# The low part of a merged branch sum formed by GpSimd instead of VectorE

## What was changed

The subtraction that forms `yy_lo` moves from VectorE's instruction stream to GpSimd's. For unit c - 1 it stands behind the two additions of unit c, and for the last unit of a group behind that of the unit before. Its wait for the rounded high part and the semaphore it signals stay as they were.

```
 # VectorE
-            def ylow(g, c):
-                dve.wait_ge(s_yh, KT * g + c + 1)
-                dve.tensor_tensor(yy_lo[:, c], ya[:, c % 2], yy_hi[:, c].bitcast(F32),
-                                  ALU.subtract).then_inc(s_yl, 1)
...
-                    if c:
-                        ylow(g, c - 1)
                     if c < KT - 1:
                         pieces(("E1", which), c - c_from, c_to - c_from)
                 if c_to == KT:
-                    ylow(g, KT - 1)
                     pieces(("E1", which), c_to - c_from - 1, c_to - c_from)
...
 # GpSimd
                         pool.tensor_tensor(ya[:, c % 2], ya[:, c % 2], yb[:, b - 1], ALU.add).then_inc(s_ya, 1)
+                    if c:
+                        ylow(g, c - 1)
+                if c_to == KT:
+                    ylow(g, KT - 1)
+
+            def ylow(g, c):
+                pool.wait_ge(s_yh, KT * g + c + 1)
+                pool.tensor_tensor(yy_lo[:, c], ya[:, c % 2], yy_hi[:, c].bitcast(F32),
+                                   ALU.subtract).then_inc(s_yl, 1)
```

## The computation

```
y = (g_f * y_f + g_p * y_p + g_m * y_m) @ w_out      # y_f, y_p, y_m = mixer output @ w_proj
x = x + gate1 * rms_norm(y, norm_g[1])
h = rms_norm(x, norm_g[2]) * (1 + scale2) + shift2
x = x + gate2 * rms_norm((silu(a) * b) @ w_ffn_out)  # a, b = split(h @ w_ffn_in)
```

## The kernel as it stood

| measure | value |
|---|---|
| median of three runs | 1938.36 us (1938.07 to 1941.24) |
| the profiled execution | 1944.64 us, span 1943.1 us |
| TensorE (PE) matmul | 1840.8 us, 95% of the span |
| VectorE (DVE) | 852.1 us, 44% |
| ScalarE (ACT) | 713.7 us, 37% |
| GpSimd (POOL) | 224.0 us, 12% |
| the additions, L2102 | 53.0 us, 48 of 1104 ns |
| the subtraction, L1814 | 24, 558 to 1136 ns, median 1114, from 858.0 to 1048.7 us |

### Its profile

One profiled execution on the slowest core, in us unless ns is written; L12 is line 12 of the kernel. 1 busy time (PEld: TensorE's weight loads), 2 busy tenths in 40 slices (PEclk: granted clock), 3 DMA queues, 4 the chain that ended last, 5 costly groups with the idle time before them and its releaser, 6 DMA issues.

```text
span 1943.1 us, 28168 instructions
## 1 busy us (share of the span) xinstructions
PE 1840.8 (95%) x10615; PEld 1778.5 (92%) x10615; DVE 852.1 (44%) x1290; ACT 713.7 (37%) x1085; POOL 224.0 (12%) x305
## 2 busy tenths in 40 slices
PE   6799999999999999689898999999999999999995
PEld 4599999989999999679788999999999999999994
DVE  6410102333344344266978564444554444643333
ACT  2321213232222222145564545444445444433331
POOL 0400001312122222332412000000000000000000
PEclk9899999999999999789999999999999999999997
DMA  5555446654455544877563443344443444444430
GB/s 213 211 207 171 141 146 214 222 167 139 133 167 167 166 166 139 221 281 243 160 201 119 140 130 121 128 135 136 130 152 122 127 141 134 127 151 129 130 120 33
DMA packets 94406, 305.06 MB, mean 157 GB/s; under 512 B 11119, under 2 KB 25378, under 8 KB 94192
## 3 DMA queue, kind: packets, MB, share of 16 engines
q1 hardware_dynamic: 52816, 191.80, 30.3%
q0 software_dynamic: 19664, 64.89, 10.8%
q10 hardware_dynamic: 21840, 47.19, 6.9%
HBM read 253.72 MB, written 50.11 MB: 156 GB/s over the span
## 4 chain that ended last, share of the span: by engine, by line
PE 84%; DVE 6%; DMA 5%; ACT 2%; issue 1%; POOL 1%; SPq 0%; ACTq 0%; DVEq 0%; POOLq 0%
PE bank L484 26%; PE bank L486 25%; PE bank L485 25%; DMA raw<-in_w_stream 1%; DVE y L1545 1%; PE bank L628 1%; DMA hf_sb<-h_scratch 1%; DVE w_lo L1466 1%; DMA o_sb<-z_scratch 1%; PE bank L865 1%; PE bank L868 1%; PE bank L657 1%; PE bank L875 1%; PE bank L883 1%; DVE yy_lo L1814 1%
## 5 line engine op out<-in xcount | busy, mean ns | idle before, releaser
L484 PE MATMUL bank<-h_hi,w_hi 128*128 128x384 f32 x2136 | 737.1, 345 | 9.9 <-DVE h_lo L1932 7.3
L485 PE MATMUL bank<-h_lo,w_hi 128*128 128x384 f32 x2136 | 724.9, 339 | 0.0
L486 PE MATMUL bank<-h_hi,w_lo 128*128 128x384 f32 x2136 | 724.5, 339 | 0.0
L1466 DVE TENSOR_TENSOR w_lo<-raw,w_hi 128x1024 fp32r<-128x1024 f32 x306 | 380.5, 1245 | 538.8 <-ACT w_hi L1082 536.2
L1082 ACT CAST w_hi<-raw 128x1024 fp32r<-128x1024 f32 x306 | 320.3, 1048 | 521.0 <-PE bank L486 386.2
L484 PEld LDWEIGHTS bank<-h_hi,w_hi 128*128 128x128 f32 x2136 | 405.5, 190 | 26.8 <-ACT z_st L1158 10.1
L485 PEld LDWEIGHTS bank<-h_lo,w_hi 128*128 128x128 f32 x2136 | 405.3, 190 | 0.8
L486 PEld LDWEIGHTS bank<-h_hi,w_lo 128*128 128x128 f32 x2136 | 404.7, 189 | 0.0
L1158 ACT ACTIVATE z_st<-bank 128x384 f32<-128x384 f32 x132 | 64.3, 490 | 341.4 <-PE bank L486 341.3
L486 PE MATMUL bank<-f_hi,w_lo 128*128 128x384 f32 x528 | 177.4, 336 | 0.0
L484 PE MATMUL bank<-f_hi,w_hi 128*128 128x384 f32 x528 | 177.4, 336 | 0.0
(11 more groups left out here) (241 smaller groups left out, 1787.7 us busy)
## 6 DMA issues: line engine op xcount, KB each, us to landing
raw<-in_w_stream SPq DMA_DIRECT2D x297, 512.0 KB, 3.6
z_scratch<-z_st ACTq DMA_DIRECT2D x44, 576.0 KB, 3.1
raw<-in_w_ada SPq DMA_DIRECT2D x48, 512.0 KB, 5.7
mg<-z_scratch ACTq DMA_DIRECT2D x24, 576.0 KB, 5.3
zt<-z_scratch POOLq DMA_DIRECT2D x27, 256.0 KB, 3.7
x_scratch<-xT POOLq DMA_DIRECT2D x8, 576.0 KB, 13.4
raw<-in_k_dft SPq DMA_DIRECT2D x9, 512.0 KB, 3.5
kv_scratch<-kv_st POOLq DMA_DIRECT2D x9, 512.0 KB, 4.7
```

Source lines behind the costliest of these rows:

```text
L484: pe.matmul(out, a_hi, b_hi, start=start, stop=False)
L485: pe.matmul(out, a_hi, b_lo, start=False, stop=False)
L486: return pe.matmul(out, a_lo, b_hi, start=False, stop=stop)
L1466: dve.tensor_tensor(w_lo[:, slot], raw[:, slot], w_hi[:, slot].bitcast(F32), ALU.subtract).then_inc(s_wlo, 1)
```

## A guess before measuring

VectorE was taken to bound the kernel in units with a residual update. About +2 us there, +3 in the first group and +1 at the group ends gave about +6, so 1944.4 us, range 1937.0 to 1950.5.

## Timing with the edit

Change in run time: +0.56%.

The change made the kernel slower: 1949.49 us, median of five runs (1946.72 to 1952.82), against 1938.36 us; ratio 1.0056, 95% interval 1.0041 to 1.0070. A second measurement, 12 runs beside 17 of before, gave 1945.65 against 1939.95 us, ratio 1.0027, interval 1.0012 to 1.0041.

The account below looks back on a forecast made before the run.

Parts of the forecast that it names:

- The ring: First token group: VectorE may overwrite a sum buffer only after GpSimd's third operation; 5.2 us a unit, where GpSimd's cycle was 4.40.
- the double PSUM banks: First token group: the banks absorb perhaps 3 of 5.6 us lost over seven units, so about +3 us.
- the residual-update units: Some thirteen units: VectorE's saved work and its waits for GpSimd nearly cancel, 0 to +0.3 us each, about +2.
- The ends of the groups: Three ends: two successive GpSimd subtractions cost about +1 us each where TensorE waits, partly repaid by VectorE, +1 in all.
- The way to the other side: GpSimd's third operation slips between VectorE's PSUM reads: thirteen units keep 0.6 us each, first group hidden, 1931 us; faster 0.13.

## Looking back

### Why the prediction was right in direction, and which step failed

The forecast was slower, by 6 us to 1944.4, within 1937.0 to 1950.5. The measured loss was 11.1 us in the first measurement and 5.7 in the second.

The main cause: GpSimd's third operation, the subtraction it was given, closes a ring through the two sum buffers (`ya`), which bounds the first token group. VectorE may overwrite a buffer only when that operation is done. VectorE waited 1.99 us in each of its steady units for the low part, the cycle (one unit to the next) rose from 4.40 to 5.17 us, and the group, from its first rounded sum to the last copy of its product with `w_out`, from 56.9 to 62.3 us. With GpSimd doing the subtraction in this group alone, the group took 62.27 us and the kernel 1.0026 times the time of before; with three sum buffers and all of the subtractions on GpSimd the group took 56.80 us and the kernel 1.0008 times that time, which can't be told from before.

- The ring was forecast at 5.2 us a unit, from two additions of 1.03 and 1.80 us and a third operation of 1.1. It measured 5.17, with 1.01, 1.81 and 0.99 in the chain of waits. That step held.
- The step that failed was that the double PSUM banks (two sets that alternate) would absorb about 3 of 5.6 us (seven units of 0.8), leaving 3. They absorbed none of the rise over the old cycle: the first group lost 5.4 us. Of these 4.6 had come by the time of the last rounding of a sum (28.87 us after the first one before, 33.49 after), the rest at the group's end. The slack had been used already: in a second trace of the kernel before, TensorE waited 1.7 us in this group. At the old cycle of 4.40 us VectorE was behind TensorE's 24 products, which set a cycle of 4.16 us once a third buffer freed VectorE. The last sum was then rounded 26.83 us after the first one instead of 28.87, and yet the group took 56.8 us with either: these 2 us were hidden, and what came on top was lost in full.
- In the residual-update units gain and loss were forecast to cancel, 0 to +0.3 us each. The cycle went from 5.50 to 5.67 us, +0.17. VectorE was rid of a subtraction that cost 1.03 us beside an addition, and the scaling took 1.11 instead of 1.37 us, but the next operations waited in its place: the residual sum `xT` took 1.25 instead of 0.62 us and the weight split 2.04 instead of 1.22. The Trainium skill, in "SBUF — State Buffer", section "Who interferes with whom", says that a VectorE instruction with two SBUF inputs contends with a GpSimd instruction that reads SBUF, through an exclusive lock, and that one with at most one SBUF input, outside certain modes, does not contend. This trace agrees: the multiplies that read one operand from PSUM stayed at 547 ns, while the scaling, `xT` and the split took 0.56, 0.63 and 0.82 us more beside GpSimd's operations than alone.
- The ends of the groups, where two subtractions follow one another on GpSimd, were forecast at +1 us each, mostly paid back, +1 in all, and with the units above at about +3 us. The cost was there: in the second group TensorE could start 2.60 us after the last addition (969.85 to 972.45), against 1.18 before (963.66 to 964.84). A return of 0.4 us shows too: VectorE's last weight split follows the last addition by 4.08 instead of 4.48 us (973.93 - 969.85, 968.14 - 963.66). Of whole stretches, the end of the first group lost 0.8 us. The second group took 80.30 to 80.90 us with GpSimd and 79.35 to 81.39 with VectorE, no difference that can be told. The third took 94.6 us on the mean of four traces with GpSimd and 93.4 of three with VectorE, +1.2, and one of the four took no longer than before (93.6). So the step was too dear by about 1 us, and with the ring's error the other way (3 forecast, 4.6 measured) the sum came to 6 us, beside 6.6 in the traces: that the two are so close is in part luck.
- The clock leaves the second group uncertain by about 1 us. The granted clock there was 0.96 in the two longer traces with VectorE (81.39 and 80.89 us) and 1.00, all at 2.4 GHz, in the third (79.35); with GpSimd it was 0.98 in three traces and 1.00 in one (80.35). The two traces at 1.00 differ by 1.0 us, the way the forecast had it, but they are one of each.
- The way to the other side, GpSimd's third operation slipping between VectorE's reads of PSUM and 1931 us, did not come about. Its price a unit was about right all the same, 0.6 us: with the third operation cut to 16 columns the residual-update units took 4.87 instead of 5.50 us, and the kernel 1928.82 against 1939.95.

What stays open is the size of the first measurement: its interval runs from 8 to 14 us, the second's from 2 to 8, and the stages account for 6 to 7. The part of the program ahead of the changed stage took 852.64 to 857.40 us in eight traces, and the changed kernel alone 852.64 and 857.04, so two runs of one kernel can differ by 4.4 us there. That this made the first measurement's loss larger is not shown, as its other runs have no trace.

### What to carry to other kernels

Before work moves to an engine that looks idle, follow the buffers that it will release: GpSimd was busy 12% of the span, and yet its third operation bounded a group, because a two-buffer ring ran through it. A third buffer took that loss away at once (1940.03 us against 1940.91 of before), so such a ring is worth counting before the move. And count an operation on GpSimd as one that takes VectorE's time as well wherever VectorE reads two SBUF operands: moving 24.9 us of work freed VectorE of only 5.6 here.

### What the runs showed of the hardware that was not expected

- The operations of the two engines took turns one by one. With GpSimd's subtraction cut to 16 columns, that operation took 0.22 us where VectorE stood idle, but 0.54 us where it started beside `xT`; the full one took 1.02 and 1.34 us. In a residual-update unit after the change each of GpSimd's three operations was followed by one of VectorE's: the scaling had ended when `xT` started (940.64), with the second addition still to end (941.48), and `xT` had all but ended when the split started (941.82), with the third operation still to end (942.78).
- VectorE's `scalar_tensor_tensor` on two SBUF operands is held up like `tensor_tensor`: 619 ns on the mean before, where it came after the two additions had ended, and 1212 ns after the change, where it started beside the second addition (940.64 to 941.90, the additions 939.19 to 941.48).
